# One hybrid decoder layer on one core: x is issued first, B and C of the scan are loaded by GpSimd's queue, and the scan's parameters and tiles are placed earlier

**Profile.** One profiled execution on the slowest core, in us unless ns is written; L12 is line 12 of the kernel. 1 busy time (PEld: TensorE's weight loads), 2 busy tenths in 40 slices (PEclk: granted clock), 3 DMA queues, 4 the chain that ended last, 5 costly groups with the idle time before them and its releaser, 6 DMA issues.

```text
span 1771.7 us, 19520 instructions
## 1 busy us (share of the span) xinstructions
PE 1504.0 (85%) x7571; PEld 873.4 (49%) x7571; DVE 566.3 (32%) x1445; ACT 285.1 (16%) x565; POOL 297.8 (17%) x403
## 2 busy tenths in 40 slices
PE   6899999889989998799878888877888889889880
PEld 5677776577766876353333333433433334333340
DVE  2779999756653123101010010100101001010015
ACT  1111012323331001011111111110111111111011
POOL 0056666433300000000000000000000000000006
PEclk9999999999997998799988989989889988988995
DMA  9423422434514934299999999999999999999974
GB/s 278 138 96 102 136 95 96 144 110 122 170 38 133 361 137 164 97 420 418 419 414 406 419 382 415 411 400 419 389 417 416 405 401 394 414 419 391 415 302 156
DMA packets 130852, 507.58 MB, mean 286 GB/s; under 512 B 23968, under 2 KB 99952, under 8 KB 103032
## 3 DMA queue, kind: packets, MB, share of 16 engines
q1 hardware_dynamic: 113504, 496.04, 71.8%
q0 software_dynamic: 5280, 9.19, 1.6%
q10 hardware_dynamic: 12016, 1.66, 0.7%
HBM read 506.01 MB, written 26.28 MB: 300 GB/s over the span
## 4 chain that ended last, share of the span: by engine, by line
DMA 32%; PE 29%; issue 2%; DVE 2%; POOL 2%; SPq 1%; ACT 1%; POOLq 0%; ACTq 0%; DVEq 0%
DMA ring<-in_w_up_dram 31%; PE bank L1310 10%; PE bank L1333 9%; PE bank L1234 6%; PE bank L1271 1%; SPq L401 1%; PE bank L943 1%; DVE arena L1837 1%; ACT arena L767 1%; ACT arena L768 1%; POOL arena L898 0%; PE bank L1201 0%; DVE arena L1844 0%; PE bank L1184 0%; POOL arena L897 0%
## 5 line engine op out<-in xcount | busy, mean ns | idle before, releaser
L1837 DVE SCALAR_TENSOR_TENSOR arena<-arena,gcol 64x512 f32<-64x512 f32 x32 | 23.8, 744 | 880.3 <-ACT arena L768 880.3
L1310 PE MATMUL bank<-arena 128*64 128x512 f32 x1024 | 246.2, 635 | 63.2 <-DMA arena<-in_w_up_dram 63.2
L1333 PE MATMUL bank<-ring,arena 128*64 128x512 f32 x1024 | 271.7, 691 | 19.2 <-DVE arena L1844 19.2
L1310 PE MATMUL bank<-ring,arena 128*64 128x512 f32 x1024 | 240.4, 621 | 35.6 <-DMA ring<-in_w_up_dram 35.5
L1310 PEld LDWEIGHTS bank<-arena 128*64 128x64 f32 x1024 | 93.1, 146 | 202.7 <-issue 202.7
L973 PE MATMUL bank<-arena,ring 128*128 128x280 f32 x768 | 187.4, 403 | 4.2 <-ACT arena L618 2.7
L1310 PEld LDWEIGHTS bank<-ring,arena 128*64 128x64 f32 x1024 | 98.0, 143 | 163.8 <-issue 163.8
L1333 PEld LDWEIGHTS bank<-ring,arena 128*64 128x64 f32 x1024 | 82.9, 158 | 184.6 <-issue 184.6
L863 POOL DMA_INDIRECT arena<-x_rows,idx_tok x34 | 32.0, 941 | 820.6 <-DVE gcol L1798 820.3
L973 PEld LDWEIGHTS bank<-arena,ring 128*128 128x128 f32 x768 | 145.0, 191 | 44.8 <-issue 8.1
L773 ACT ACTIVATE arena<-bank 64x512 f32<-64x512 f32 x128 | 75.8, 592 | 346.7 <-PE bank L1333 345.6
(11 more groups left out here) (336 smaller groups left out, 1440.2 us busy)
## 6 DMA issues: line engine op xcount, KB each, us to landing
ring<-in_w_down_dram SPq DMA_DIRECT2D x64, 2048.0 KB, 19.3
arena<-in_w_gate_dram SPq DMA_DIRECT2D x32, 2048.0 KB, 24.5
arena<-in_w_up_dram SPq DMA_DIRECT2D x32, 2048.0 KB, 31.4
ring<-in_w_gate_dram SPq DMA_DIRECT2D x32, 2048.0 KB, 28.4
ring<-in_w_up_dram SPq DMA_DIRECT2D x32, 2048.0 KB, 34.4
ring<-in_w_in_dram SPq DMA_DIRECT2D x20, 2048.0 KB, 8.5
ring<-in_w_out_dram SPq DMA_DIRECT2D x8, 2048.0 KB, 11.5
ring<-in_s_w_glu_dram SPq DMA_DIRECT2D x2, 2048.0 KB, 8.4
```

Of the source, the lines that this page charges most:

```text
L1310: ins = pe.matmul(PB[b][at:at + CAP, :], xgT[b][:, kk, :], slot(s, KD // 2)[:, k, :], start=(kk == 0), stop=(kk == KD - 1))
L1333: ins = pe.matmul(PB[2 + cc // 2][at:at + CAP, :], hT[:, f, :], slot(DOWN[half], KF // 2)[:, k, cc * 512:(cc + 1) * 512], start=(f == 0), ...
L1837: STT(hh[0:CAP, :], sg[0:CAP, :], gcol[b][:, 0:1], up[0:CAP, :], ALU.mult, ALU.mult).then_inc(h_made, 1)
```

**Old kernel.**

| what | value |
|---|---|
| time, median of 3 runs | 1772.85 us (1771.25 to 1775.17) |
| the profiled execution's own time | 1773.67 us |
| its span | 1771.7 us |
| busy: TensorE, VectorE, ScalarE, GpSimd | 1504.0, 566.3, 285.1, 297.8 us |
| eight loads of the small vectors issued, on SyncE's queue | 1.62 to 4.59 us |
| the last three loads of x issued, on the same queue | 4.63 to 6.03 us |
| B and C issued, on ScalarE's queue | 15.82 to 43.35 us |

**Task.**

```python
def _layer(x, s5_h_re, s5_h_im, hg_S, lb, p, segments):
    xn = _rmsnorm(x, p['norm_mix'])
    z = xn @ p['w_in']                       # 2048 -> 5120: u | q | f | i | g, 1024 each
    ...
    y_s5, s5_re, s5_im = _s5(u, ...)         # complex diagonal scan, 64 groups x 64 states
    y_s5 = jax.nn.gelu(y_s5)
    y_s5 = y_s5 * jax.nn.sigmoid(y_s5 @ p['w_glu'] + p['b_glu'])
    y_hg, S_new = _hgrn2(q, f_raw, i_in, g, lb, hg_S, p['hg_gain'], segments)
    x = x + jnp.concatenate([y_s5, y_hg], axis=-1) @ p['w_out']
    x = x + _hier_moe(_rmsnorm(x, p['norm_ffn']), ...)   # 32 experts of 2048 x 512

def _s5(u, h0_re, h0_im, A_re, A_im, log_step, B_re, B_im, C_re, C_im, D_skip):
    step = jnp.exp(log_step)[:, None]
    mag = jnp.exp(step * A_re)
    Ab_re = mag * jnp.cos(step * A_im)
    Ab_im = mag * jnp.sin(step * A_im)
    ...                                      # fr, fi from A and Ab
    Bb_re = fr[..., None] * B_re - fi[..., None] * B_im
    Bb_im = fr[..., None] * B_im + fi[..., None] * B_re
    ...                                      # h = scan(Ab, Bb u)
    y = einsum(C_re, h_re) - einsum(C_im, h_im) + D_skip * u
```

**Modification.** SyncE issues all three tiles of x and then the small vectors. The four loads of B and C leave ScalarE's queue and go to GpSimd's, behind a wait for the last tile of x. The three sets of parameter work move from the places (2, 0), (3, 0), (3, 4) to (1, 1), (2, 6), (3, 0), written as (step, eighth). The first scan tile moves from place (4, 0) to (3, 2), and the 32 tiles are spread over the 102 eighths from there in place of 96. The logarithm of the forget gate follows one step sooner.

```diff
         EIGHTHS = 8
         S5_TILES = {}
+        S5_AT = EIGHTHS * (NB - 1) + 2
         for j in range(NJ):
-            at = EIGHTHS * NB + j * EIGHTHS * (NW - NB) // NJ
+            at = S5_AT + j * (EIGHTHS * NW - S5_AT) // NJ
             S5_TILES[divmod(at, EIGHTHS)] = j
...
-        PARAMETERS_AT = [(NB - 2, 0), (NB - 1, 0), (NB - 1, 4)]
+        PARAMETERS_AT = [(NB - 3, 1), (NB - 2, 6), (NB - 1, 0)]
...
-        LN_STEP = STEP_OF[F_TILE + NH - 1] + 1
+        LN_STEP = STEP_OF[F_TILE + NH - 1]
...
                     sp.dma_start(xraw[at:at + rows.shape[0], tile, :], rows).then_inc(x_loaded[tile], 16)
-                if tile == TILE_ORDER[0]:
-                    load_vectors()
+            load_vectors()
...
                 token_rms(xraw, xsq, tile, x_rms)
-            for z, (bn, cn) in enumerate((("s5_B_re", "s5_C_re"), ("s5_B_im", "s5_C_im"))):
-                act.dma_start(Braw[z], t[bn][0].rearrange("(j g) p c -> (g p) j c", g=2)).then_inc(bc_loaded, 16)
-                act.dma_start(Craw[z], t[cn][0].rearrange("(i g) c p -> (g c) i p", g=8)).then_inc(bc_loaded, 16)
...
-                if n == PARAMETERS_AT[0][0]:
+                if n == PARAMETERS_AT[1][0]:
                     for z, ang in ((1, ang_sin), (0, ang_cos)):
...
             step = Chain(pool, pool_step)
+
+            pool.wait_ge(x_loaded[TILE_ORDER[-1]], 16 * len(token_rows(TILE_ORDER[-1])))
+            for z, (bn, cn) in enumerate((("s5_B_re", "s5_C_re"), ("s5_B_im", "s5_C_im"))):
+                pool.dma_start(Braw[z], t[bn][0].rearrange("(j g) p c -> (g p) j c", g=2)).then_inc(bc_loaded, 16)
+                pool.dma_start(Craw[z], t[cn][0].rearrange("(i g) c p -> (g c) i p", g=8)).then_inc(bc_loaded, 16)
```

**Estimate beforehand.** It took TensorE and VectorE together as the scan stretch's bound. A first tile 17 to 23 us earlier was to leave 13 us at the last product over h, everything behind shifting: 1759.5 us, 8 times in 10 within 1752 to 1769.

**Effect.** Change in run time: -1.0%.

The changed kernel takes 1755.14 us (1754.1 to 1758.21) beside 1773.88 us of the kernel before: a ratio of 0.9897, 95% interval 0.9876 to 0.9919, 18.7 us less by the medians and 18.3 us by the ratio. Its profiled execution took 1755.8 us, with a span of 1753.9 us.

What follows compares the result with a forecast made beforehand.

Steps and rivals of the forecast that it cites:

- the places: Start of the scan: the tiles' place moves up by six eighths of a step at 1.9 us, 11.4 us earlier.
- that an earlier first tile brings an earlier end: Scan stretch, bound by TensorE and VectorE together: it ends earlier only if its first tile starts earlier.
- The prediction's sum for the first tile: First scan tile: x, the evacuation, the places and the wait together make it 17 to 23 us early.
- a late evacuation: Before the first scan tile: an evacuation made late by ScalarE goes away, 2.7 us gained.
- the wait at the B transposes: TensorE's 6.12 us wait for the padded B at 80.61 us mostly goes, at most 6 us gained.
- x first as 3 us gained: Kernel start: all of x comes about 3 us earlier, first projection near 22 us instead of 24.90.
- 13 us at the last product over h: End of the scan stretch, at 335.47 us: it comes 13 us sooner, not following the first tile in full.
- some 2.4 per 40 us: Scan stretch: TensorE's waits for VectorE while both are full, some 2.4 us per 40 us, count toward the end.
- The rival: GpSimd's descriptors for B and C take 150 us, B transposes wait until about 180 us, time near 1865 us; slower 0.09.
- that all behind shifts with it: After the last product over h: the untouched rest of the kernel shifts by the same 13 us.

**Why the prediction was right in its time, and where its terms missed.**

The changed kernel takes 1755.14 us, 18.7 us less than 1773.88 us by the medians. The prediction said 1759.5 us, within 1752 to 1769 us, faster with a chance of 0.85.

**The main cause.** The scan tiles are worked off by VectorE while TensorE does the projections. Their start was late because ScalarE's queue took from 15.82 to 43.35 us to issue B and C, and ScalarE's exponentials, which the scan's parameters need, stood behind these issues. Lines of the kernel before:

```profile
16.25 11.55 ACTq L597 DMA_DIRECT2D arena<-in_s_C_re_dram  x1
...
31.45 11.90 ACTq L597 DMA_DIRECT2D arena<-in_s_C_im_dram  x1
...
46.56 0.28 DVE L1383 TENSOR_TENSOR arena<-arena 32x128 f32<-32x128 f32 x1 [21.44 <-ACT arena L603]
```

VectorE stood 21.44 us for ScalarE there. B and C themselves weren't late: VectorE took them up at 61.31 us without a wait. GpSimd issues the same four loads in 6.1 us, while it has nothing else to do, and ScalarE is free. With that move alone the kernel took 1761.87 us (ratio 0.9936, 0.9918 to 0.9953), 11.5 us of the gain. The earlier places alone brought 7.1 us (1766.26 us, ratio 0.9957): TensorE then stood 12.1 us at the first parameter transposes, whose data waited for the exponentials. Both together, with x in its old order, brought 22.1 us (1751.21 us beside 1773.34 us), so behind the moved queue the places are worth 10.7 us.

The Trainium skill, Perfetto Trace Analysis, section What "DMA-bound" means, says that the time of DMA slices on the issuing engine's track is the making of descriptors and not the moving of data. The 11.55 and 11.90 us issues of 256 KB each on ScalarE's queue agree in so far as ScalarE did nothing else in that time: its table load for the exponentials began at 44.97 us, 1.6 us behind the last of them, with two small issues between. They don't agree with a cost by the runs of the load itself: the two loads of B, 4096 runs each, were issued in 0.39 and 3.59 us, and the two of C behind them, 1024 runs each, took the 11.55 and 11.90 us. What held the queue there isn't shown.

**Right: that an earlier first tile brings an earlier end.** The prediction's sum for the first tile was x 3 us, a late evacuation 2.7 us, the places 11.4 us and at most 6 us of the wait at the B transposes, 17 to 23 us in all. The first scan product came 21.5 us sooner (102.01 to 80.55 us), inside that, and the places' part, six eighths of a step at 1.9 us, is 11.4 us of it: with only the tiles put back, that product came 14.4 us later (94.99 us), 3.1 us of it from a later and slower first projection. The late evacuation (2.7 us) and the wait at the B transposes (6.12 us) went in full; I had kept some of the second, expecting GpSimd to land B and C a little late. VectorE came to them at 38.83 us and didn't wait. That the sum came out was in part luck: x gave nothing, and 2.8 us of slow clock behind the wait, which no term held, came in its place.

**Wrong: x first as 3 us gained.** The prediction had all of x 3 us sooner and the first projection near 22 us. ScalarE began its last pass over x at 11.89 us in place of 13.79 us, only 1.9 us sooner, and the first projection began at 25.10 us, against 24.90 us before, and at a clock of 0.72. B and C left GpSimd's queue at 12.18 us, as soon as x was in, and from 18 to 24 us the DMA engines moved only 178 GB/s with them, where they moved 323 GB/s before. TensorE waited 2.34 us for the first weights, where it had waited 1.52 us for VectorE's last copy of x before. Held back until those weights had landed, B and C let the first projection begin at 23.32 us with the clock at 1.00, and the kernel took 1748.69 us (ratio 0.9853). With x first as the only change it took 1775.15 us beside 1775.44 us.

**Mis-sized: how much of the early start the end keeps.** The prediction said that the end can't follow in full, and took 13 us at the last product over h; it was 19.3 us (335.47 to 316.16 us), nearly all of the 21.5 us at the start. Its sum was 3 us of x, the 2.7 us evacuation, most of the 6 us wait and "some 2.4 per 40 us" of TensorE's waits for VectorE. Taken as written, the last term would be 14 us over the 233 us between the two products; the 13 us have room for it once. Measured, it was 7.4 us: 6.2 us for banks and 1.2 us at the last tile. The clock was left out: behind the 6.12 us wait 32 projection instructions and 16 transposes took 8.74 and 3.65 us, against 7.71 and 1.91 us at full clock, 2.8 us together, and behind a later wait 24 instructions took 7.13 us against 5.45 us, 1.7 us. Against these stand 0.2 us of the later first projection and 1.65 us of its slow clock. With the evacuation and the wait at the B transposes in full that makes 18.9 of the 19.3 us. With the tiles back at their old places in the changed kernel, waits for VectorE of 4.3 and 3.81 us came back and the time was 1767.47 us.

The places also set the pace. From 200 to 240 us TensorE was busy 37.63 of 40 us and VectorE 39.45 before, and 40.00 and 39.45 after. With 32 tiles over 96 eighths the first scan product and the last product over h lie 233.3 to 233.5 us apart, in the kernel before, with the queue alone, with x first alone and with the tiles put back; over 102 eighths they lie 235.6 us apart, in the changed kernel and in the three others with these places, and TensorE doesn't wait for banks. So in either form the end follows the first tile, less 2 us for the wider spread.

**The other side.** The rival was that GpSimd makes 10,240 descriptors at the rate of its 64-row gathers, 0.94 us each, and the kernel ends near 1865 us. A load of 4096 runs took it 1.95 or 2.40 us and one of 1024 runs 0.89 or 0.95 us, so the time of a load doesn't grow with its runs at that rate (1024 runs would be 15 us). That most of a gather's own 0.94 us is a fixed cost fits this, but no run changed a gather. The Trainium skill, DMA: Bandwidth & Descriptors, section Issuing engine by pattern, gives a simple load to SyncE and says "HWDGE (sync/scalar) is generally faster; SWDGE (gpsimd) is generally more flexible". For these short runs this case measured the opposite in the issuer's time, 27.5 us on ScalarE's queue and 6.1 us on GpSimd's, and in the time to landing, 18.6 to 24.5 us a load and 9.8 to 11.3 us.

**Missed: that all behind shifts with it.** The prediction let everything behind the last product over h shift by the same time. The experts' first product came 24.1 us sooner (724.52 to 700.46 us), 4.8 us more than that product. 1.6 us of this are the 32 products over h themselves, which took 3.67 us and take 2.09 us. 3.3 us lie between two groups of TensorE's work for the heads' attention, first of the kernel before, then of the changed one:

```profile
508.26 0.39 PE L1141 MATMUL bank<-arena,ring 16*128 16x16 f32 x2
...
545.94 7.83 PE L1184 MATMUL bank<-arena,ident 8*128 8x280 f32 x16 [2.62 <-DVE arena L1655]
```

```profile
488.32 0.39 PE L1143 MATMUL bank<-arena,ring 16*128 16x16 f32 x2
...
522.72 7.72 PE L1186 MATMUL bank<-arena,ident 8*128 8x280 f32 x16 [3.18 <-DVE arena L1657]
```

From one to the other it takes 37.7 us in the kernel before and with x first alone, and 34.4 us in the changed kernel and in the five others. The kernel before had a clock of 0.80 from 500 to 550 us, the changed one 0.90 from 480 to 530 us. So the gain comes back in every profile with the queue or the places moved, and with either alone; why either brings it stays open. A part was given back: from the experts' first product to the start of the last group of them it took 992 us before and 994.7 us after, and 991.9 to 995.3 us in the six other kernels, and that last group took 9.95 us in place of 7.09 us (7.09 to 8.78 us in the others). So the whole span is 17.8 us shorter. These 2.7 and 2.9 us are of the size of what such profiles scatter by.

**What to carry to other kernels.**

Loads of many short runs can hold the engine that issues them far longer than their bytes suggest (1 MB in runs of 64 and 256 B held ScalarE for 27.5 us): look at the issuing queue's lengths in the timeline, and put such a load on an engine that has nothing to do then. Moving work to an earlier place pays in full only when what it needs is there earlier too; here the freed queue alone brought 11.5 us and the earlier places alone 7.1 us, and both with the old order of x 22.1 us. A load that is freed to start sooner competes with whatever is needed next, so order it behind that: holding 1 MB behind the first weights was worth another 6 us by the medians, 3.5 us of it seen in the scan's stretch.

**What was not expected of the hardware.**

The page's queue table counts B and C as 12,016 less 1,712 packets on ScalarE's queue before and as 320 packets more on GpSimd's after, for 1.05 MB:

```profile
q0 software_dynamic: 5600, 10.24, 2.0%
q10 hardware_dynamic: 1712, 0.61, 0.2%
```

The packets under 512 B fell from 23,968 to 13,728, by exactly 10,240, the number of runs. The loads' time to landing fell as well, from 18.6 to 24.5 us each to 9.8 to 11.3 us. They disturb the weights in another way: with them on ScalarE's queue the engines moved some 310 GB/s for nearly 30 us, with them on GpSimd's the rate fell to between 125 and 231 GB/s for some 8 us and stood at about 350 GB/s behind that.

A wait of 2.34 us for the first weights was followed by a clock of 0.72 from 24 to 30 us, and one of 4.32 us by 0.63, with 0.80 for the next 6 us. The 12.1 us wait was followed by 0.50 from 54 to 60 us. The 2.7 us wait before the change left it at 1.00 from 48 to 54 us. So a wait of TensorE often cost more than its length, and the length alone doesn't say when.
